# A hybrid decoder step: the state-space scan of layer 0 with buffers per tile, its order interleaved across engines, and old states carried on inside the output projection

## The diff under test

Buffers per tile (`xdt`, `xw`, `y`, `decay`, `cumT`, the sums), C B^T copied to SBUF, and eight state buffers, four of them in unused halves of ring slots. The state loads go to SP's queue. PE's list becomes: `z` groups with tails, mean, sums, token-major turns and variance between them; then exponents of tiles 0 and 1 ahead of their results; the old states turned and multiplied between the steps of tiles 1 and 2; and the samples' added states (`carry`) between blocks of the output projection, whose first half takes tile by tile. `d_skip` times x and the inverse root for part A's norm (320 numbers in each partition, in place of `Sqrt` on ACT and `RECIPROCAL` on DVE) go to POOL. The sums for `decs` come from the last column of the samples' running sums in place of `dA_rows`. New states are written over the old ones. Cut to its core (the helpers without a body here, `results`, `exponents`, `gated` and so on, hold the loop bodies of before, per tile):

```diff
@@ -308,32 +308,35 @@
+        SPARE = RING + SLOT
+        xdt = [at(o, NH, HP) for o in (TMP, SPARE, TMP)]
+        xw = [at(o, NH, HP) for o in (TMP + D, SPARE + D, TMP + D)]
+        y = [at(o, NH, HP) for o in (TMP + 2 * D, FREE + D, TMP + 2 * D)]
+        decay = [at(FREE, NH, P), at(HT, NH, P), at(SPARE + 2 * D, NH, NS)]
...
+        small = [mixT[:, CA + 5 + i, :] for i in range(3)]
+        h_old = [at(o + D * i, KD, P) for o in (RING + SLOT // 2, RING + 2 * SLOT + SLOT // 2, XBC, XBC + 2 * D) for i in range(2)]
+        p_last = at(Z, KD, P)
+        h_oldT = at(TAIL + D, D)
...
+        CUM, CB, AROW, STATES, RESULTS, CARRIED = 3, 4, (0, 1), (5, 6), (2, 7), (3, 4)
+        MIX = {(0, 0): 5, (0, 1): 6, (0, 2): 2, (1, 0): 7, (1, 1): 3, (1, 2): 4}
+        CARRY = [(0, 2, 0), (0, 2, 4), (0, 2, 8), (1, 0, 0), (1, 0, 4), (1, 1, 0), (1, 1, 4), (1, 2, 0)]
...
+            def load_state(b):
+                sp.dma_start(h_old[b], inp["state_ssm"][0, b].rearrange("(c h) p n -> (h p) c n", h=2)
+                             ).then_inc(sem(f"h_old{b // 2}"), 16)
...
+            for b in range(2):
+                load_state(b)
+            sp.wait_ge(sem("z_mm"), 6)
+            load_piece0(10)
+            for b in range(2, 4):
+                load_state(b)
+            sp.wait_ge(sem("conv_b_ready"), XC)
+            sp.wait_ge(*reached("tails_xp_mm"))
+            for b in range(4, NB):
+                load_state(b)
+            sp.wait_ge(sem("y_mm"), 3)
+            sp.wait_ge(sem("inter_acc"), 2 * NB)
+            sp.wait_ge(sem("state_mm"), 2)
+            load_piece0(9)
...
                 if j < NSLOT0:
-                    sp.wait_ge(sem("mix_out_mm"), 5 if j == 0 else 8)
+                    if j == 0:
+                        sp.wait_ge(sem("h_stored0"), 64)
+                    sp.wait_ge(sem("mix_out_mm"), 4 if j == 0 else 7)
...
-            pool.wait_ge(sem("conv_b_ready"), XC)
-            for b in range(2):
-                load(h_old[b], ssm_in[b], f"h_old{b}")
-            for i in range(3):
-                rsqrt(grs, gms, 2, 2 + i)
-                if i == 1:
-                    pool.wait_ge(sem("p_ssm_ready"), 2)
-                    load(out["p_ssm"][0, 0].rearrange("(c h) p n -> (h p) c n", h=2), h_new[0], "p_ssm_stored")
-                    for b in range(NB):
-                        pool.wait_ge(sem("h_new_ready"), KD * (b + 1))
-                        load(ssm_out[b], h_new[b % 2], f"h_stored{b % 2}")
-                        if b + 2 < NB:
-                            pool.wait_ge(sem("h_oldT_mm"), 2 * b + 2)
-                            load(h_old[b % 2], ssm_in[b + 2], f"h_old{b % 2}")
+            pool.wait_ge(*reached("var_ready"))
+            pool.tensor_tensor(small[2], small[1], K["half"][:, 0:1].to_broadcast([P, T]), ALU.pow).then_inc(*reaches("ua_rstd_ready"))
+            pool.wait_ge(sem("rows_in"), 16 * 10)
+            for i, t0, n in TILES:
+                pool.wait_ge(sem("xdt_ready"), i + 1)
+                xt = x_tok[0:n, i, :].rearrange("p (h q) -> p h q", h=NH)
+                pool.tensor_tensor(xt, xt, rows["e_d_skip"][0:n].unsqueeze(2).to_broadcast([n, NH, HP]),
+                                   ALU.mult).then_inc(*reaches(f"x_skip{i}_ready"))
+            rsqrt(grs, gms, 2, 2)
+            rsqrt(grs, gms, 2, 3)
+            pool.wait_ge(sem("p_ssm_ready"), 2)
+            load(out["p_ssm"][0, 0].rearrange("(c h) p n -> (h p) c n", h=2), p_last, "p_ssm_stored")
+            rsqrt(grs, gms, 2, 4)
+            for b in range(NB):
+                pool.wait_ge(sem("h_new_ready"), KD * (b + 1))
+                load(out["s_ssm"][0, b].rearrange("(c h) p n -> (h p) c n", h=2), h_old[b], f"h_stored{b // 4}")
             rsqrt(rstd, ms, 3, RSTD[1])
...
+            z_silu(0)
+            act.wait_ge(*reached("tails_u_mm"))
...
+            z_silu(1)
+            act.wait_ge(*reached("tails_xs_mm"))
             for j in range(3):
-                copy(tail_xp[0:3, 512 * j:512 * j + 512], bank(5 + j)[0:3, :], "tails_ready")
                 copy(tail_xs[0:24, 512 * j:512 * j + 512], bank(j)[0:24, :], "tails_ready")
+            z_silu(2)
+            act.wait_ge(*reached("tails_xp_mm"))
+            for j in range(3):
+                copy(tail_xp[0:3, 512 * j:512 * j + 512], bank(j)[0:3, :], "tails_ready")
+            act.wait_ge(sem("rows_in"), 16 * 10)
+            own.link(act.activation(neg_a, rows["e_a_log"], ACT.Exp))
+            act.activation(neg_a, neg_a, ACT.Copy, scale=-1.0).then_inc(*reaches("neg_a_ready"))
             act.wait_ge(*reached("dt_abs_ready"))
             own.link(act.activation(dt_log, dt_abs, ACT.Exp, scale=-1.0))
             act.activation(dt_log, dt_log, ACT.Ln, bias=1.0).then_inc(*reaches("dt_log_ready"))
...
+            z_silu(3)
+            xbc_silu(range(4))
+            z_silu(4)
             act.wait_ge(*reached("ua_centred"))
             act.activation(squares, ua, ACT.Square).then_inc(*reaches("squares_ready"))
-            act.wait_ge(*reached("var_ready"))
-            act.activation(small[2], small[1], ACT.Sqrt).then_inc(*reaches("std_ready"))
+            xbc_silu(range(4, 7))
+            act.wait_ge(sem("tails_stored"), 16 * 12)
+            token_major(0)
+            z_silu(5)
+            xbc_silu(range(7, 10))
+            token_major(1)
+            xbc_silu(range(10, 12))
+            token_major(2)
...
+            decays(0)
+            decays(1)
+            old_state(0)
+            decays(2)
+            group_squares(0)
+            for b in range(1, 4):
+                old_state(b)
+            group_squares(1)
+            old_state(4)
+            for g in range(2):
+                act.wait_ge(sem("p_ssmT_mm"), g + 1)
+                copy(p_last[:, 4 * g:4 * g + 4, :], bank(STATES[g], 4, P), "p_ssm_ready")
+            for b in range(5, NB):
+                old_state(b)
             act.wait_ge(*reached("ua_normed"))
...
+                ins = pe.transpose(bank(c // 4)[0:24, (c % 4) * P:(c % 4 + 1) * P], xbc_last[:, c, :], ident)
+            ins.then_inc(*reaches("tails_xs_mm"))
+            z_group(2)
+            pe.wait_ge(sem("tails_ready"), 5)
+            for c in range(XC):
+                ins = pe.transpose(bank(c // 4)[0:3, (c % 4) * P:(c % 4 + 1) * P], xbc_p[:, c, 256:259], ident)
+            ins.then_inc(*reaches("tails_xp_mm"))
             pe.wait_ge(sem("ua_ready"), CA)
-            pe.wait_ge(sem("tails_ready"), 8)
             for c in range(CA):
                 ins = mm(bank(3)[:, 0:T], ones, ua[:, c, :], c == 0, c == CA - 1)
             ins.then_inc(*reaches("mean_mm"))
+            z_group(3)
+            z_group(4)
+            pe.wait_ge(*reached("dA_ready"))
+            pe.wait_ge(*reached("ua_centred"))
...
+            pe.wait_ge(sem("xbcT_ready"), 4)
+            pe.wait_ge(sem("tails_ready"), 8)
+            token_major(0)
             pe.wait_ge(*reached("squares_ready"))
             for c in range(CA):
                 ins = mm(bank(4)[:, 0:T], ones, squares[:, c, :], c == 0, c == CA - 1)
             ins.then_inc(*reaches("var_mm"))
...
+            z_group(5)
+            pe.wait_ge(sem("xbcT_ready"), 8)
+            token_major(1)
+            pe.wait_ge(sem("xbcT_ready"), 10)
+            token_major(2)
+            pe.wait_ge(*reached("cum_taken"))
...
+            ins.then_inc(*reaches("dA_sum_mm"))
...
+            exponents(0)
+            pe.wait_ge(*reached("var_ready"))
+            pe.wait_ge(sem("xbcT_ready"), XC)
+            pe.wait_ge(sem("x_tok_ready"), 6)
+            for i, t0, n in TILES:
...
+                ins.then_inc(sem("cb_mm"), 1)
+            exponents(1)
+            turn_old(0)
+            results(0)
+            pe.wait_ge(sem("h_oldT_ready"), 2)
+            end_state(0)
+            pe.wait_ge(*reached("decs_ready"))
+            from_old(0)
+            exponents(2)
+            results(1)
+            pe.wait_ge(sem("p_state_ready"), 2)
+            pe.wait_ge(sem("decay_ready"), 12)
+            for g in range(NG):
+                ins = mm(bank(AROW[g]), xbcT[:, 10 + g, P:2 * P], p_state[:, 512 * g:512 * g + 512], True, True)
+            ins.then_inc(*reaches("inter_mm"))
+            turn_old(1)
+            pe.wait_ge(sem("h_oldT_ready"), 4)
+            end_state(1)
+            from_old(1)
+            turn_old(2)
+            turn_old(3)
+            from_old(2)
+            results(2)
+            turn_results(0)
+            turn_old(4)
+            from_old(3)
+            for g in range(2):
+                pe.wait_ge(sem("h_oldT_ready"), 9 + g)
+                for c in range(4):
+                    ins = pe.transpose(bank(STATES[g], 4, P)[:, c, :], p_state[:, (4 * g + c) * P:(4 * g + c + 1) * P], ident)
+                ins.then_inc(sem("p_ssmT_mm"), 1)
+            from_old(4)
+            turn_old(5)
+            turn_results(1)
+            turn_old(6)
+            from_old(5)
+            turn_old(7)
```

(84 more changed lines are left out.)

504 lines of the change are left out of this document (241 added, 263 removed).

## What the kernel has to compute

```python
a_val, a_gate, z, xbc, dt_raw = split_cols(h @ w_in, E_SPLIT)
ya = silu(layer_norm(causal_dw_conv(a_val * sigmoid(a_gate), ...)))   # part A, width 31
xs, bm, cm = split_cols(silu(causal_dw_conv(xbc, ...)), ...)          # width 4
dt = softplus(dt_raw + dt_bias);  a_cum = cumsum(dt * a)              # 16 heads
decay = where(causal, exp(a_cum[t] - a_cum[s]), 0)
wts = (C B^T) * decay * dt;  y = wts @ x                              # inside a chunk
states = sum(exp(a_cum[-1] - a_cum) * dt * x * B)                     # of each chunk
h = h * exp(a_cum[-1]) + states                                       # carried on
y = y + exp(a_cum) * (C h_start);  y = y + d_skip * x
yb = group_rms_norm(y * silu(z)) * ssm_norm
out = concatenate([ya, yb]) @ w_out                                   # 1536 rows
```

## The kernel as it stood

| | us |
|---|---|
| median of 3 runs | 2025.81 (2024.93 to 2027.0) |
| the profiled execution, its own time | 2025.72 |
| its span | 2024.1 |
| PE busy | 1773.3 (88%) |
| DVE busy | 1200.9 (59%) |
| ACT busy | 830.2 (41%) |
| mean granted clock of TensorE | 0.908 of full |

### Profiler output for the unedited kernel

One profiled execution on the slowest core, in us unless ns is written; L12 is line 12 of the kernel. 1 busy time (PEld: TensorE's weight loads), 2 busy tenths in 40 slices (PEclk: granted clock), 3 DMA queues, 4 the chain that ended last, 5 costly groups with the idle time before them and its releaser, 6 DMA issues.

```text
span 2024.1 us, 22096 instructions
## 1 busy us (share of the span) xinstructions
PE 1773.3 (88%) x8266; PEld 1344.4 (66%) x8266; DVE 1200.9 (59%) x1497; ACT 830.2 (41%) x859; POOL 130.9 (6%) x218
## 2 busy tenths in 40 slices
PE   6996767697999988783889799999999999999995
PEld 4653545337989945653566488877887788778884
DVE  1794332305444423489510398877888788868883
ACT  1115111004333211303420277757676667656762
POOL 3001001100000002306210000000000000000000
PEclk9998557798999989895897799999999999999997
DMA  8312002215554221205250279989998899979992
GB/s 273 114 56 90 0 11 83 63 64 196 173 187 150 90 96 57 66 20 147 64 167 0 94 277 356 369 286 332 328 374 296 313 327 388 325 278 322 386 319 90
DMA packets 167303, 385.84 MB, mean 191 GB/s; under 512 B 30599, under 2 KB 69640, under 8 KB 167067
## 3 DMA queue, kind: packets, MB, share of 16 engines
q1 hardware_dynamic: 158354, 363.59, 51.1%
q0 software_dynamic: 8848, 20.88, 3.7%
HBM read 377.55 MB, written 7.19 MB: 190 GB/s over the span
## 4 chain that ended last, share of the span: by engine, by line
PE 79%; DVE 11%; ACT 6%; DMA 2%; issue 1%; POOL 1%; POOLq 0%; DVEq 0%; ACTq 0%
PE psum L1198 70%; PE psum L1589 2%; DVE zone L2172 1%; ACT parts L1131 1%; DVE zone L2171 1%; PE psum L1336 1%; PE psum L1334 1%; PE psum L1702 1%; DMA zone<-state_ssm 1%; DVE parts L2292 1%; ACT arena L867 1%; PE psum L1384 1%; ACT zone L867 1%; DMA arena<-state_conv_b 1%; PE psum L1578 1%
## 5 line engine op out<-in xcount | busy, mean ns | idle before, releaser
L1198 PE MATMUL psum<-parts 128*128 128x512 f32 (+3 forms) x5100 | 1048.0, 367 | 32.4 <-DVE parts L1979 8.3
L1198 PEld LDWEIGHTS psum<-parts 128*128 128x128 f32 (+1 forms) x5100 | 873.2, 188 | 195.7 <-issue 18.3
L2292 DVE TENSOR_TENSOR parts<-arena,parts 128x2048 fp32r<-128x2048 f32 (+1 forms) x280 | 603.8, 2168 | 128.7 <-ACT parts L1131 127.5
L1131 ACT ACTIVATE parts<-arena 128x2048 fp32r<-128x2048 f32 (+1 forms) x280 | 509.6, 1822 | 248.3 <-PE psum L1198 241.6
L1198 PE MATMUL psum<-arena 128*128 128x320 f32 (+9 forms) x1200 | 304.6, 413 | 12.2 <-ACT arena L927 7.6
L1198 PEld LDWEIGHTS psum<-arena 128*128 128x128 f32 (+2 forms) x1200 | 198.6, 200 | 121.3 <-issue 62.8
L1198 PE MATMUL psum<-arena,zone 128*128 128x512 f32 (+6 forms) x454 | 150.7, 507 | 10.1 <-DVE zone L1896 6.7
L1198 PEld LDWEIGHTS psum<-arena,zone 128*128 128x128 f32 (+4 forms) x454 | 79.8, 218 | 81.9 <-issue 65.6
L999 ACT ACTIVATE parts<-arena 128x1024 fp32r<-128x1024 f32 x66 | 67.4, 1057 | 107.9 <-PE psum L1198 107.9
L867 ACT ACTIVATE zone<-psum 128x512 f32<-128x512 f32 (+10 forms) x81 | 34.2, 466 | 178.2 <-PE psum L1198 67.1
L1979 DVE TENSOR_TENSOR parts<-arena,parts 128x1024 fp32r<-128x1024 f32 x66 | 78.6, 1223 | 32.7 <-ACT parts L999 32.7
(11 more groups left out here) (345 smaller groups left out, 1068.7 us busy)
## 6 DMA issues: line engine op xcount, KB each, us to landing
arena<-o_we_down SPq DMA_DIRECT2D x88, 1024.0 KB, 5.2
arena<-o_we_gate SPq DMA_DIRECT2D x64, 1024.0 KB, 6.2
arena<-o_we_up SPq DMA_DIRECT2D x64, 1024.0 KB, 5.3
arena<-o_we_gate SPq DMA_DIRECT2D x32, 768.0 KB, 4.3
arena<-o_we_up SPq DMA_DIRECT2D x32, 768.0 KB, 4.3
arena<-e_w_in SPq DMA_DIRECT2D x7, 2048.0 KB, 18.5
arena<-e_w_gate SPq DMA_DIRECT2D x11, 1024.0 KB, 5.5
arena<-e_w_up SPq DMA_DIRECT2D x11, 1024.0 KB, 8.0
```

Of the source, the lines that this page charges most:

```text
L1131: act.activation(hi_piece(i, words), raw_piece(i, words), ACT.Copy).then_inc(behind("piece_hi"), 1)
L1198: return pe.matmul(dst, w, m, start=start, stop=stop)
L2292: dve.tensor_tensor(lo_piece(i, words), raw_piece(i, words), hi_piece(i, words).bitcast(F32), ALU.subtract).then_inc(behind("piece_lo"), 1)
```

## Timing with the edit

New time over old: 0.949, so faster.

The changed kernel takes 1923.9 us (median of 4 executions: 1925.65, 1924.44, 1923.43 and 1916.71) against 2025.7 beside it: ratio 0.949, 95% interval 0.9466 to 0.9515. The forecast was 1921, range 1898 to 1946. In the profiled execution (1925.65 us, span 1924.0) the output projection ends at 354.1 in place of 453.6; what follows is as before.

A forecast was written before the change was run, and what follows sets the result against it. The prediction saw layer 0 bound by a chain hopping between engines and waiting for state loads. Its pieces put the output projection's end at 348.3 in place of 453.6, so 2025.7 - 105 = 1921 us, range 1898 to 1946.

The forecast's parts named there:

- Up to the exponents: Layer 0 from `z` at 121.0: small entries between the `z` groups, all done at 182.1; before, exponents began at 203.1.
- What moved to GpSimd: `pow` of 320 columns takes 51 us, 170.3 to 221.4; first skip product behind it done at 222.7; the step to distrust.
- the straight line from 2 and 30 numbers: GpSimd's `pow` cost, 0.71 us for 2 numbers and 5.13 for 30, extended at 0.158 a number to 320.
- cheap in bulk: Rival on GpSimd's `pow`: 320 numbers don't cost 320 times one, `gated(0)` at 206, 19 us less, 1902; chance 0.08.
- held up by VectorE: Rival: `pow` stands still while VectorE reads two SBUF operands, ends 15 to 25 us later; 1941 with 20; chance 0.12.
- The clock: TensorE's granted clock, 0.50 in the exponents before, taken as full up to the stall for GpSimd and half after it.
- The page's sentence on transposes: Skill page says the clock gate's full state doesn't engage for transposes; by it the half-clock rival would come out.
- half clock from 180 on: Rival: exponents 0 and 1 take 2 x 16.6, results 0 7, `gated(0)` at 231, 8 us later: 1929; chance 0.24.
- GpSimd as the bound: TensorE through at 211 and VectorE at 206, both standing until GpSimd's first skip product at 222.7.
- From there on: From the skip to the projection: results 1 with `inter` 10.2, six further samples 19, last product 263.5, projection starting at 268.
- The projection: Output projection: 144 records 62 us, eight carries 16.4, turn of tile 2 with its copy 1.9; ends at 348.3.
- The whole: Whole kernel: projection ending at 348.3 in place of 453.6, 105 us saved, 1921 us; chance of this sum 0.5.

The follow-up runs named there:

- e6: Changed kernel with the stretch ahead of the exponents back in the old order, scan behind it as changed: 1938.6 us, ratio 0.9574.
- e3: Changed kernel with exponents contracting over 128 rows and GpSimd's power replaced by ScalarE's square root and VectorE's reciprocal: 1898.7 us, ratio 0.9374.
- e2: Changed kernel with the exponents' products contracting over 128 zero-padded rows in place of 16, power left on GpSimd: 1917.4 us, ratio 0.9472.
- e12: The changed kernel run again without any edit, five executions: 1923.8 us, ratio 0.9498.
- e4: Changed kernel with the eight carries in a stretch of their own ahead of the output projection: 1962.7 us, ratio 0.9683.
- e5: Changed kernel with each state from the third on loaded only when the state two before it has been turned: 1927.2 us, ratio 0.9527.
- e1: Changed kernel with GpSimd's power replaced by ScalarE's square root and VectorE's reciprocal, exponents still over 16 rows: 1916.0 us, ratio 0.9486.
- e9: As e3, but with the exponents' products contracting over 64 rows in place of 128: 1908.9 us, ratio 0.9417.
- e10: As e3, with the four `ya` activations moved on ScalarE to behind the squares of tile 1: 1895.2 us, ratio 0.9357.
- e11: As e10, with the three skip products moved from GpSimd to VectorE: 1894.6 us, ratio 0.9345.

## Afterwards

### Why the prediction was right, and what was wrong in it

**Up to the exponents.** Held to within a microsecond at each stop: `z` group 4 at 163.2 (163.7), running sums 165.5 (166.0), group 5 at 176.2 (176.7), last channel 175.9 (176.5), `dA_sum` 181.3 (182.1), VectorE's stall behind `dt_log` 4.86 (5.2).

**What moved to GpSimd.** The trace shows one record of 51.44 us from 169.83 (51 from 170.3): the straight line from 2 and 30 numbers held at 320, and the rival "cheap in bulk" is out. The skip product took 1.88, not 1.23; the Trainium skill (GPSIMD Engine Reference, 3.1), from which 2.2 was estimated, was nearer. The first skip is done at 223.1 (222.7). The rival "held up by VectorE" is out for `pow`: it took 51.44 us here and 51.35 in e6 with other work of VectorE beside it, and the line without any hold-up gives 51. It holds for the multiplies (last section): the third took 2.29 us here, and one took 3.95 in e3, in place of 1.9. The rival "cheap in bulk" was right in what it would have been worth: 18.7 us from e2 to e3, against its 19.

**The clock.** This step failed: "I take full clock up to the stall, half after it". It did not hold to a stall: with TensorE busy throughout, the clock fell at 183 and stayed at 0.50 to 215. e2 puts full clock back: it ends the projection at 347.5, where the prediction has 348.3, and stands at 1917.4. So this one step is worth 6.5 us, and it is why the profiled projection ends at 354.1. The rows at 1.00 that I argued from the earlier trace rows were of records with 128 rows; that the exponents have 16 was in the text as a mere remark for the rival. The page's sentence on transposes (the Trainium skill, TensorE: Matmul & The Clock Gate, Part 4) was not the cause: the granted clock was 1.00 here too from 165 to 181, with the token-major turns, and from 241 to 271, with the turns of the old states.

**The rival "half clock from 180 on"** had the mechanism and missed the price. Exponents 0 and 1, with C B^T, took 33.0 us (33.2), but behind them the clock came back within the turn of the first old state and results 0 (4.10 us and not 7), so `gated(0)` starts at 223.3 and not at 231. That is why its 1929 was 5 us too high.

**GpSimd as the bound.** The prediction had VectorE wait there for 17 us. It waited 0.18 us (3.30 in e12), since the slow exponents filled the time. (The prediction has PE through at 211, though its own terms, 182.1 + 17 + 9 + 4, make 212.1; in e2, at full clock, it was 209.9. Nothing hangs on it, as PE waits there.) The bound was there, as e2 (18.77 us) and e6 (8.17) show; it was covered.

**From there on.** Results 1 with `inter` 10.61 (10.2). Six further samples with what stands between them 23.1 us (23.5). `ya` behind the last copy and the projection waiting for it: as said. The projection 82.7 (80.3): 1.7 of the difference is its start at less than full clock (22.53 for its first 48 records, 20.84 in e3).

**The whole.** 1923.9 against 1921. By the prediction's way of counting, 2025.7 - 99.5 gives 1926.2, the profiled execution took 1925.65, and the median lies 1.7 under it. That it came within 3 us is in part luck. The clock made it 6.5 us longer than the sum allows, while with the clock as predicted (e2) the time is 1917.4, 3.6 under the sum: 0.8 of this lies before the end of the projection, the rest mostly behind it, where the stretch was 2.9 us shorter than in the kernel before. And half clock cost only 6.5 us because GpSimd's `pow` held the join at 223 in either case.

The sign and the 5% come from waits that no longer stand on the path, and these were read rightly. Three parts of this were taken back by a run: the carries (e4, 39 us), the order in front (e6, 15, with `pow` started later by it) and the early state loads (e5, 3 to 6). Some 40 of the 102 us, the buffers per tile and the old states between the steps of the tiles, have no run of their own: for them the timelines before and after speak, and no experiment.

### What to carry to other kernels

A product over few rows saved nothing here. In these runs it cost the granted clock, and 2.14 us in place of 1.75 where the clock held; where the operand can be padded with zeros, as here for one clearing, 128 rows are cheaper than 16. When an engine's list and another's end together, as `pow` and the exponents here, a profile gives each a wait of nearly nothing and neither edit alone shows its worth: take both away once. When a kernel has several courses, a difference of two medians can be one of how often each course came (e1): set like beside like. And small steps that hop between two engines belong inside a stretch in which TensorE has other work, for the hand-offs and for the clock.

### What the runs showed of the hardware that I had not expected

- The granted clock in the exponents by rows of the product, `pow` gone in all three: 16 rows (e1) 0.50 from 183, 1.00 from 197 behind the full products and 0.50 again from 217; 64 rows (e9) the same up to 217 and then 1.00; 128 rows (e3) 1.00 throughout. TensorE had no gap in any of the three between 183 and 197. Each is one profiled execution, and in the changed kernel's own, with 16 rows, the clock stayed at 0.50 from 183 to 215.
- With 16 rows the same program takes several courses: 1915.6 to 1926.5 us in e1, 1916.7 to 1926.6 for the changed kernel. With 128 rows the spread was smaller in e2 (1916.9 to 1919.8), e3 (1897.1 to 1900.0) and e10 (1894.1 to 1896.8), but not in e11 (1890.2 to 1897.3).
- GpSimd's and VectorE's multiplies with both operands in SBUF stretch each other, as if one was served after the other. In e3:

```profile
196.11 3.95 POOL L819 TENSOR_TENSOR zone<-zone,arena 128x1024 f32<-128x1024 f32 x1 [13.84 <-DVE arena L2063]
208.56 1.90 POOL L819 TENSOR_TENSOR zone<-zone,arena 64x1024 f32<-64x1024 f32 x1 [8.50 <-DVE arena L2063]
```

```profile
198.62 2.53 DVE L2082 TENSOR_TENSOR arena<-arena 128x1024 f32<-128x1024 f32 x1 [0.32 <-ACT arena L1004]
201.07 1.21 DVE L2073 TENSOR_TENSOR arena<-arena,zone 128x1024 f32<-128x1024 f32 x1
```

  The product started at 196.11 beside VectorE's multiplies, which kept their 1.21 up to 198.3, and was out at 200.06; VectorE's next one began at 198.62 and ended at 201.15, 1.1 us behind it, about what it takes alone. Beside VectorE's copy and add from PSUM (221.79 and 223.26 in the changed kernel) two of them took 3.77, 1.88 each. The Trainium skill (GPSIMD Engine Reference, 8) names contention with VectorE's instructions that have two SBUF inputs; the trace agrees for the multiplies. It shows none with `pow`: beside it VectorE's multiplies of two SBUF operands kept their 1.22.
